# HGRN levels begun beside the attention's end, low-rank mixing placed behind them, and the branch stage reordered

## The edit

On PE, the first pairs of HGRN (level -1) move up behind the last head's attention product, and one list of filling blocks serves all the later stages, with other block counts. On DVE, the copy of the keys goes, the low-rank mixing moves from the middle of the levels to behind them, the states come ahead of the token shift, and clears of `bm` and `km` go to ACT. On ACT, exponentials of levels 0 and 1 move up into the last head. The rate matrices are loaded once the HGRN keys are free. In the branch stage the gate's sigmoids come before the last tile's deviation, its output comes before the next branch's split, and the order of banks is set by their release.

```diff
-FILL_MANY = {..., "intra": 2, "chunk": (1, 2, 3, 4, 5, 6, 7)}
+FILL_MANY = {..., "intra": 1, "chunk": (1, 3, 4, 5, 6, 7)}
-FILL_LAST = {"pairs": 1, 2: 1, 3: 1, 4: 1, 5: 1, ...}
+FILL_LAST = {"pairs": 1, 2: 1, 3: 1, 4: 2, 5: 2, ...}
 # PE
+                def hgrn_pairs(lev):
+                    if lev >= 0:
+                        pe.wait_ge(*after("hg_K", L, lev))
+                    else:
+                        pe.wait_ge(*after("hg_kx", L))
+                    kk_, qq_ = hg_k if lev < 1 else hg_K, hg_q if lev < 0 else hg_Q
...
                     ins.then_inc(*step("sby_done", L, h))
+                    if h == 3:
+                        hgrn_pairs(-1)
                     advance(fill, 8)
                 run(fill)
...
-                for lev in range(-1, len(HG_LEVELS)):
...
-                    if lev < 6:
-                        advance(fill, 7)
-                run(fill)
+                fill = all_projections()
+                for lev in range(len(HG_LEVELS)):
+                    hgrn_pairs(lev)
+                    advance(fill, (8, 8, 8, 8, 7, 5, 0)[lev])
...
-                advance(fill, 3)
-                rates_pe(pe, take, L, 0)
+                advance(fill, 4)
                 for t in range(NT - 1):
...
-                    if t < 2:
-                        advance(fill, 3)
+                rates_pe(pe, take, L, 0)
...
                 advance(fill, 9)
                 key_norms_pe(pe, take, L, 0)
-                advance(fill, 6)
+                advance(fill, 18)
                 for ft in range(4):
                     rwkv_core_pe(pe, take, used_last, lambda n: advance(fill, n), L, ft)
                 output_gate_pe(pe, take, L, 3)
                 run(fill)
+                for m in range(4):
+                    used_last(("gate", L, 0, 0, m))
+                used_last(("rwg", L, 3))
...
                             output_pe(pe, take, L, 3)
+                            used_last(("rwg", L, 3))
+                            used_last(("rwo", L, 3))
 # SP
             def load_rwkv(L):
-                sp.wait_ge(*after("hg_glast", L))
+                sp.wait_ge(*after("hg_K", L, 99))
 # ACT
-                        nc.scalar.activation(hg_g[:, m, :], bank(m)[:, :], ACT.Silu)...
+                        nc.scalar.activation(hg_g[:, m, :], bank(m)[:, :], ACT.Copy)...
...
+                    if h == 3:
+                        hgrn_decays(L, 0)          # exponentials of a level
+                        now("hg_kx", L)
+                        nc.scalar.activation(pieces(hg_Q, 1)[:, :, 0, :], pieces(hg_q, 1)[:, :, 0, :], ACT.Copy)
+                        nc.scalar.activation(pieces(hg_K, 2)[:, :, 1, :], pieces(hg_k, 2)[:, :, 1, :], ACT.Copy)...
                     now("sby_done", L, h)
...
+                    if h == 3:
+                        hgrn_decays(L, 1)
                     hgrn_inputs(L, h)
...
-                nc.scalar.activation(hg_Q[:, :, :], hg_q[:, :, :], ACT.Copy).then_inc(*step("hg_Q0", L))
...
+                    if lev == 3:
+                        nc.scalar.activation(hg_g[:, :, :], hg_g[:, :, :], ACT.Silu).then_inc(*step("hg_silu", L))
...
-                rkv_inputs(L, 0)
+                now("lora_mix", L, 0)
+                nc.scalar.activation(lora_x[0:64, 0, :], lora_x[0:64, 0, :], ACT.Tanh).then_inc(*step("lora_act", L, 0))
+                rkv_inputs(L, 0, (0,))
                 rates(L, 0)
+                rkv_inputs(L, 0, (1, 2))
+                # both sigmoids of lora_x, then bm and km are cleared here
...
-                deviation(L, 3)
                 now("rwg_done", L, 3)
                 for half in range(2):
                     for br in range(3):
+                        if half == 0 and br == 1:
+                            deviation(L, 3)
 # DVE
-                now("sb_y", L, 3)
-                now("hg_Q0", L)
-                now("hg_lf", L, 3)
...
-                v.tensor_copy(hg_K[:, :, :], hg_k[:, :, :])
-                chain(v.memset(hg_att[:, 0, :, :, :], 0.0))
...
-                    if lev == 4:
-                        lora_mix(L)
...
-                v.tensor_copy(bm[:, :, :, 0, :]..., all_units(mask64(R64_EYE)))
-                v.memset(bm[:, :, :, 1, :], 0.0)
-                v.memset(km[:, :, :, :, :], 0.0)
+                lora_mix(L, 0)
+                # states of t = 0, 1, 2
+                lora_mix(L, 1)
+                lora_mix(L, 2)
                 # rk_sum, starts, then the token shift (prepare_dve)
...
+                        if half == 0 and br == 1:
+                            for _ in output_dve(v, now, chain, L, 3):
+                                pass
                         if half or br:
                             now("dense_done", "branch", ...)
                             split_branch(half, br)
-                            if half == 0 and br == 1:
-                                for _ in output_dve(v, now, chain, L, 3):
-                                    pass
```

More of the change, by code:

```diff
@@ L63 @@
 R_LNG, R_LNB, R_MU, R_W0, R_A0, R_KK, R_KA, R_RK, R_LB, R_HN, R_GNG, R_GNB = 0, 32, 64, 79, 83, 87, 91, 95, 99, 107, 111, 115
-FILL_MANY = {"pairs": 1, 2: 2, 3: 2, 4: 3, 5: 3, "last": 2, "solve": 2, "intra": 2, "chunk": (1, 2, 3, 4, 5, 6, 7)}
+FILL_MANY = {"pairs": 1, 2: 2, 3: 2, 4: 3, 5: 3, "last": 2, "solve": 2, "intra": 1, "chunk": (1, 3, 4, 5, 6, 7)}
 FILL_FEW = {"pairs": 1, 2: 1, 3: 2, 4: 2, 5: 2, "last": 1, "solve": 1, "intra": 1, "chunk": (1, 3, 5, 6, 7)}
-FILL_LAST = {"pairs": 1, 2: 1, 3: 1, 4: 1, 5: 1, "last": 1, "solve": 1, "intra": 0, "chunk": (2, 5)}
+FILL_LAST = {"pairs": 1, 2: 1, 3: 1, 4: 2, 5: 2, "last": 1, "solve": 1, "intra": 0, "chunk": (2, 5)}
 FILL_PLACES = [FILL_MANY, FILL_MANY, FILL_FEW, FILL_LAST]
@@ L230, in build @@
                 rkv = sb(o2, "rkv", [P, 3, SEQ])
+                starts = sb(o2, "starts", [P, SEQ])
                 w_up = sb(o2, "w_up", [P, 512])
@@ L233, in build @@
                 rk_sum = sb(o2, "rk_sum", [P, 4, P])
-                starts = sb(o2, "starts", [P, SEQ])
                 rw_sw = sb(o2, "rw_sw", [P, SEQ])
@@ L336, in rates_pe @@
             if ft == 0:
-                pe.wait_ge(*after("lora_act", L))
+                pe.wait_ge(*after("lora_act", L, 0))
                 pe.wait_ge(*after("rw_wts", L))
@@ L351, in output_gate_pe @@
         def output_gate_pe(pe, take, L, ft):
+            if ft == 0:
+                pe.wait_ge(*after("lora_act", L))
             b = take(("rwg", L, ft), ("rw_yT", L, ft), core_banks_of(ft + 1))
@@ L358, in output_pe @@
             pe.wait_ge(*after("rw_gated", L, ft))
-            b = take(("rwo", L, ft), ("rw_yT", L, ft), core_banks_of(ft + 1))
+            b = take(("rwo", L, ft), ("rw_yT", L, ft), core_banks_of(ft + 1) if ft < 3 else range(8))
             for t in range(NT):
@@ L701, in core_dve @@
             now("rw_kept", L, ft)
+            if ft == 0:
+                now("rw_clear", L)
             for hd in range(2):
@@ L1008, in hg_projections @@
                                          among=dense_banks)
+                def hgrn_pairs(lev):
[4 more added lines that the diff above has]
+                    kk_, qq_ = hg_k if lev < 1 else hg_K, hg_q if lev < 0 else hg_Q
+                    for two in range(2):
+                        b = take(("hga", L, lev, two), ("hg_att", L, lev, two), core_banks)
+                        for t in (2 * two, 2 * two + 1):
+                            for h in range(4):
+                                c = 256 * (t % 2) + HALF * h
+                                for cp in range(2):
+                                    early = slice(t * P + HALF * cp, t * P + HALF * cp + HALF)
+                                    if lev < len(HG_LEVELS) - 1:
+                                        ins = nc.tensor.matmul(b[unit(cp), c:c + HALF], kk_[:, h, early], qq_[:, h, early],
+                                                               start=True, stop=True)
+                                    elif cp == 0:
+                                        late = slice(t * P + HALF, t * P + P)
+                                        ins = nc.tensor.matmul(b[unit(0), c:c + HALF], kk_[:, h, early], qq_[:, h, late],
+                                                               start=True, stop=True)
+                        ins.then_inc(*step("hga_done", L, lev, two))
                 fill = hg_projections()
@@ L1033, in _, with all_projections @@
                     ins.then_inc(*step("sby_done", L, h))
+                    if h == 3:
+                        hgrn_pairs(-1)
                     advance(fill, 8)
                 run(fill)
-                def rwkv_projections():
+                def all_projections():
                     yield from dense(("lora", L), hT, True, lambda m: ("lora_in", L, m), among=dense_banks)
                     yield from dense(("rkv", L, 0), hT, True, lambda m: ("rkv_in", L, 0, m), among=dense_banks)
-                fill = rwkv_projections()
```

(125 more changed lines are left out.)

## The computation

```python
def hybrid_mixer(h, w_in, ...):
    u_rw, u_sb, u_hg, u_gate = split_cols(h @ w_in, IN_SPLITS)
    y_rw = rwkv7_mix(u_rw, ...)          # token shift, low-rank rates, 64-token chunks
    y_sb = stick_breaking_attention(q, k, v)      # 4 heads
    hq, hf, hi, hg = split_cols(u_hg, HG_SPLITS)
    y_hg = hgrn2_mix(hq, hf, hi, hg, lb, hg_norm_g)
    g_rw, g_sb, g_hg = split_cols(jax.nn.sigmoid(u_gate), [D_MODEL] * N_BRANCH)
    merged = g_rw * (y_rw @ w_br_rw) + g_sb * (y_sb @ w_br_sb) + g_hg * (y_hg @ w_br_hg)
    return merged @ w_out
# rwkv7_mix:  u = u + (token_shift(u) - u) * mu
#             w from tanh(xw) @ w_up, a from xa @ a_up, g = sigmoid(xg) @ g_up
# hgrn2_mix:  att = q . exp(G_t - G_s) . k (causal), state carried, o * silu(out_gate)
```

## Where the time went without the edit

| what | before |
|---|---|
| time, median of 3 runs | 3166.0 us (3162.68 to 3166.46) |
| the profiled execution | 3162.28 us, span 3160.2 us |
| mean granted clock of PE | 0.984 |
| PE busy | 3018.1 us (96%) |
| POOL busy | 2350.3 us (74%) |
| DVE busy | 1380.2 us (44%) |
| ACT busy | 628.4 us (20%) |

### Its profile

The page is one execution under the profiler, slowest core; times in us unless marked ns, Lnnn a source line. Parts: engine busy times, 40 slices in busy tenths (PEclk is TensorE's granted clock), DMA queues, the critical chain, the costliest instruction groups (busy, mean ns, idle before and its releaser), DMA issues. The chain is left out here.

```text
span 3160.2 us, 47691 instructions
## 1 busy us (share of the span) xinstructions
PE 3018.1 (96%) x20178; PEld 2460.4 (78%) x20178; DVE 1380.2 (44%) x1779; ACT 628.4 (20%) x1023; POOL 2350.3 (74%) x1877
## 2 busy tenths in 40 slices
PE   8999999889989999999899999998999899999996
PEld 7888877677768888888788888776777688888884
DVE  4221333766636563211852214248665375622127
ACT  1000125443310020000310002354432100200011
POOL 8988786743249989888899888867331599898875
PEclk9999999999989999999999999999999899999998
DMA  4332332111013333323233223321110133333322
GB/s 138 100 100 94 100 120 61 43 44 39 29 41 94 126 95 106 100 94 100 87 94 107 94 100 107 105 57 47 40 46 16 54 94 126 100 107 94 100 87 87
DMA packets 201488, 266.60 MB, mean 84 GB/s; under 512 B 12305, under 2 KB 130429, under 8 KB 201277
## 3 DMA queue, kind: packets, MB, share of 16 engines
q1 hardware_dynamic: 194624, 243.51, 25.3%
q10 hardware_dynamic: 6652, 20.05, 1.7%
HBM read 257.22 MB, written 6.29 MB: 83 GB/s over the span
## 5 line engine op out<-in xcount | busy, mean ns | idle before, releaser
L1169 POOL TENSOR_TENSOR w_hi<-w_raw,zero 128x512 fp32r<-128x512 f32 (+2 forms) x936 | 1088.3, 1163 | 703.4 <-PE ps L848 661.8
L1172 POOL TENSOR_TENSOR w_lo<-w_raw,w_hi 128x512 fp32r<-128x512 f32 (+2 forms) x936 | 1288.5, 1377 | 73.5
L848 PE MATMUL ps<-hT_hi,w_hi 128*128 128x512 f32 (+1 forms) x2368 | 933.7, 394 | 35.7 <-DVE y_raw L793 15.6
L848 PE MATMUL ps<-hT_hi,w_lo 128*128 128x512 f32 (+1 forms) x2368 | 909.3, 384 | 0.0
L848 PE MATMUL ps<-hT_lo,w_hi 128*128 128x512 f32 (+1 forms) x2368 | 908.8, 384 | 0.0
L848 PEld LDWEIGHTS ps<-hT_hi,w_hi 128*128 128x128 f32 x2368 | 446.3, 188 | 148.2 <-POOL w_lo L1172 22.5
L848 PEld LDWEIGHTS ps<-hT_hi,w_lo 128*128 128x128 f32 x2368 | 445.7, 188 | 89.5
L848 PEld LDWEIGHTS ps<-hT_lo,w_hi 128*128 128x128 f32 x2368 | 446.9, 189 | 84.6 <-issue 2.9
L1723 DVE TENSOR_TENSOR act_raw<-silu,ps 128x512 f32<-128x512 f32 x88 | 59.9, 681 | 616.9 <-PE ps L848 616.9
L848 PE MATMUL ps<-w_hi,aT_hi 128*128 128x512 f32 x704 | 274.7, 390 | 0.0
L848 PE MATMUL ps<-w_lo,aT_hi 128*128 128x512 f32 x704 | 274.1, 389 | 0.0
(11 more groups left out here) (303 smaller groups left out, 3558.3 us busy)
## 6 DMA issues: line engine op xcount, KB each, us to landing
w_raw<-in_w_in SPq DMA_DIRECT2D x104, 512.0 KB, 3.6
w_raw<-in_ffn_wg SPq DMA_DIRECT2D x176, 256.0 KB, 2.8
w_raw<-in_ffn_wu SPq DMA_DIRECT2D x176, 256.0 KB, 3.1
w_raw<-in_ffn_wd SPq DMA_DIRECT2D x88, 512.0 KB, 3.6
w_raw<-in_w_in SPq DMA_DIRECT2D x96, 128.0 KB, 2.3
w_raw<-in_w_out SPq DMA_DIRECT2D x16, 512.0 KB, 3.8
w_raw<-in_ple_gate SPq DMA_DIRECT2D x16, 512.0 KB, 3.7
ln_rows<-in_ln_g ACTq DMA_DIRECT2D x8, 512.0 KB, 4.0
```

The costliest lines, as they stand in the source:

```text
L848: ins = nc.tensor.matmul(o, l_, r_, start=first, stop=last, skip_group_check=into is not None)
L1169: nc.gpsimd.tensor_tensor(w_split[0][:, q, kk, 0:w], w_raw[:, r, kk, 0:w], zero[:, 0:1].to_broadcast([P, w]), ALU.add).then_inc(*step("w_h ...
L1172: nc.gpsimd.tensor_tensor(w_split[1][:, q, kk, 0:w], w_raw[:, r, kk, 0:w], w_split[0][:, q, kk, 0:w].bitcast(F32), ALU.subtract).then_inc( ...
```

## Timing with the edit

Faster: a run takes 1.8% less time than it did.

The changed kernel takes 3106.0 us (median of 4 runs, 3102.9 to 3107.4) against 3165.4 us of the kernel before, run again beside it, a ratio of 0.9815 with a 95% interval of 0.9803 to 0.9828: 59.4 us less. The profiled execution took 3102.9 us, with a span of 3101.1 us.

The account below looks back on a forecast made before the run. The prediction took PE to bound the kernel almost everywhere. About nine tenths of 54.3 us of waits plus 5 us of clock, some 54 us, were to be recovered: 3166 - 54 = 3112 us, range 3088 to 3142 us.

Parts of the forecast that it names:

- That PE bounds, and that its losses are all there is to win: Whole kernel: PE bounds almost everywhere with unchanged work, so the change can win only what PE loses in the mixers.
- Four waits of PE: Both layers: scaled queries 17.9 us, last RWKV output 15.6, first RWKV pairs 12.8, gate's sigmoid banks 8.0; about nine tenths recovered.
- 18 filling blocks in place of 6: Before the first RWKV pairs: mixing lengthens the way there, but these blocks should mostly cover the wait, 12.8 us over both layers.
- The clock, 5 us over both layers: HGRN levels: granted clock 0.94 over 80 us loses 4.8 us per layer; half counted, some 5 us over both layers.
- DVE at the end of the levels about 19 us earlier: HGRN levels: 10.56 us idle and 1.73 us key copy mostly go, 7.3 us mixing moves behind; more than PE waits there.
- The branch stage: Earlier output and order of banks should take most of PE's two waits there, 15.6 and 8.0 us over both layers.
- The forecast way to a slower kernel: Mixing between keys and rates delays rates and key norms 7.3 us per layer: 3181 us; chance of over 0.2% slower 0.06.

## Looking back

### Why the prediction was right in its sum and wrong in two of its terms

**The sum.** It forecast 3112 us, 54 us less than before; the kernel measured 3106.0, 59.4 us less. The main cause is that PE, which bounds this kernel, no longer waits at two places in each layer, and no longer runs at low clock behind those waits. With the branch stage alone put back the kernel took 3139.3 us, so 33.3 of the 59.4 us belong to it; with only the start of the HGRN levels put back behind the attention it took 3121.9, so 15.9 us belong to that. The low-rank mixing put back into the levels cost 4.1 us, with intervals that overlap. One order on ScalarE made the changed kernel 18.2 us slower, as told below. If the parts added up, 24 us would be left for what was not tried by itself: the 18 blocks and the other block counts, the copy of the keys that went, the clears that ScalarE took over, the earlier load of the rate matrices. No run shows that they add up, or which of these carries what.

That the sum came within 6 us is in part luck, for two errors offset each other. Some 49 us of waiting and 5 of clock were forecast; PE's idle time fell by 40.5 us and its busy time by 18.6.

**That PE bounds, and that its losses are all there is to win: right.** The same 20178 matmuls were run, and less idle time and less busy time of PE make up the whole 59.1 us by which the span shrank.

**Four waits of PE, together 54.3 us, nine tenths of them recovered: too much.** They were the waits for HGRN's scaled queries, for the last RWKV output, for the gate's sigmoids and before the first RWKV pairs. 12.3 us of them are left (0.4 before the HGRN pairs, 11.9 before the first RWKV pairs), so 42.0 were recovered, 77%. The wait for the last output (15.6 us) and that for the gate's sigmoids (8.0) went to nothing, as forecast.

**The step that failed: 18 filling blocks in place of 6 should cover most of the wait before the first RWKV pairs.** It went only from 12.8 to 11.9 us. The blocks would have covered it. But the same change puts the copies of RWKV tile 1's projections ahead of tile 0's key norms on ScalarE. These projections end among the 18 blocks, which follow the key sums on PE; ScalarE stood 11.1 us before the copies, and the key norms, which the pairs wait for, stood behind them. With the two put back in the old order and nothing else, the wait was gone and the kernel took 3087.9 us, 18.2 below the changed one. So had this step held, the forecast would have been 24 us too high. The diff above is shortened and leaves this order out; the whole diff of the two kernels has it, and the prediction passed over it. What it named instead, that the mixing lengthens the way to the pairs, is not what kept the wait: with the copies behind the key norms the mixing is still behind the levels, and PE does not wait.

**The clock, 5 us over both layers: the term that was mis-sized.** PE's busy time fell by 18.6 us with the number of matmuls unchanged. The prediction took the granted clock of one stretch, the HGRN levels (0.94 over 80 us), and counted half of what it cost. For that stretch the size was fair: from 560.00 to the first RWKV pairs PE's busy time fell by 1.7 us in the first layer (101.4 to 99.7, with 924 and 930 matmuls on record). The branch stage was left out, and lost more: from the last RWKV product to the output projection busy time fell by 6.2 us (187.3 to 181.1, with 802 and 799 matmuls), and the clock rose from 0.96 to 1.00. With the branch stage alone put back, PE's busy time over both layers was 12.2 us longer (3011.7 after 2999.5). In the trace before, PE stood 4.02 us for the gate's sigmoid, and then:

```profile
903.46 0.77 PE L848 MATMUL ps<-yT_hi,w_hi 128*128 128x512 f32 x1 [4.02 <-ACT gate_s L1603]
904.02 0.63 PE L848 MATMUL ps<-yT_lo,w_hi 128*128 128x512 f32 x1
904.45 0.63 PE L848 MATMUL ps<-yT_hi,w_lo 128*128 128x512 f32 x1
...
908.54 0.39 PE L848 MATMUL ps<-yT_hi,w_hi 128*128 128x512 f32 x1
908.77 0.39 PE L848 MATMUL ps<-yT_lo,w_hi 128*128 128x512 f32 x1
```

These are starts of one and the same product: 0.43 us apart from 904.02 on, 0.23 us from 908.54 on, the lower and the full clock (1.2 and 2.4 GHz). The same stands behind the wait of 7.79 us for the last output, from 926.5 to 932.2. So each of these waits cost more than its own length. The same goes for the wait before the first RWKV pairs: without it PE was idle 10.8 us less and busy 5.7 us less over both layers. The Trainium skill, "TensorE: Matmul & The Clock Gate", section "What's actually happening", says that the throttled state is the default and that activity releases it; the lower level behind both waits agrees. The Trainium skill, same page, section "Wait — 56ns, not 53.3ns?", gives 426.7 ns between starts at the lower level and 215.7 at the upper for 512 columns. The 0.43 us here agree, the 0.23 are a little longer.

**DVE at the end of the levels about 19 us earlier: 15.2 measured** (635.8 to 620.6). The idle time and the copy of the keys went, the mixing left the levels; but DVE now waits for PE between the levels, 5.9 us in the first layer. For PE this lost nothing: it waits 0.4 us there.

**The branch stage: right, and more than one part of the change does it.** With the old order of banks alone put back nothing was lost that can be measured (1.6 us, intervals overlapping). With the two orders on ScalarE and VectorE put back and the banks kept, about 7.3 us were lost, of which the waits show 2.9 us per layer for the gate's sigmoids. Only both together cost 33.3. For the wait on the last output either way is nearly enough (0.7 us per layer left with the old banks, none with the old orders): PE takes no bank that the output still holds, or the output is done ahead of the split. For the sigmoids it is the order above all, as the new banks alone leave 2.9 of 5.0 us per layer. Before, the deviation, a step of the last RWKV tile's normalization, went first on ScalarE, with a table load at every change of function:

```profile
899.67 0.21 ACT L1443 ACTIVATE gn_st<-gn_st 128x8 f32<-128x8 f32 x1 [3.17 <-DVE gn_st L775]
899.90 1.28 ACT L1444 ACT_TABLE_LOAD   x1
901.19 0.21 ACT L1444 ACTIVATE gn_st<-gn_st 128x8 f32<-128x8 f32 x1
901.42 1.28 ACT L1603 ACT_TABLE_LOAD   x1
902.72 2.06 ACT L1603 ACTIVATE gate_s<-ps 128x512 f32<-128x512 f32 x4
```

ScalarE first stood 3.17 us for VectorE's statistics of that tile; then came two tiny operations of 0.21 us, each with a table load of 1.28 us behind it. So the four sigmoids began only at 902.72, while PE waited for the bank from 899.4. The Trainium skill, "ScalarE: Activation LUTs", section "What ACT_TABLE_LOAD costs", puts a load at about 1283 ns and a switch, with a drain, at 2.66 us in all: the load agrees with the 1.28 us here, the switch doesn't, for here the next function starts 1.29 to 1.30 us after the load began.

**The forecast way to a slower kernel**, the mixing delaying rates and key norms by its 7.3 us per layer, did not come: rates are still waited for 4.9 us over both layers, after 5.2.

### What to carry to other kernels

Where an engine with in-order work bounds the kernel, put no operation that waits for that engine's later work ahead of one that it will wait for sooner: the copies that stood before the key norms here cost 18.2 us, for they waited for some of the very filling blocks that were meant to hide the wait. Price a wait with the clock behind it, in every stretch where the granted clock is low and not only in the stretch one looks at. When a change carries two protections against the same wait, undoing one of them shows little (1.6 and 7.3 us here, against 33.3 for both); undo them alone and together before saying which does the work.

### What was not expected of the hardware

The size of what follows a wait: behind one of 5.96 us the 32 small matmuls of the first RWKV pairs took 1.98 us, and 1.10 us with no wait ahead of them. Over the program, with the five waits before HGRN's pairs and the branch stage's four gone or nearly gone, PE's busy time fell by 18.6 us at an unchanged number of matmuls, beside 40.5 us of idle time.
